# Three weight units get split buffers outside the ring, and the next unit is split whole ahead of the norm

## The chip, the cores and the metric

One core of one Trainium2 chip runs the whole kernel. The metric is the device time of one execution in microseconds (us); the median of three runs of the kernel before is 974.28 us (972.61 to 974.79).

## What is computed

Two small transformer blocks in a row, batch 1, 256 tokens, width 1024, all in float32. Cut to the order of the stages, with the kernel's stage names beside them:

```python
# first block, layer 0: differential attention and Fourier mixing, then a gated feed-forward
h = modulate(rmsnorm(x), shift, scale)
x = x + gate * (mixer(h @ w_in) @ w_out)              # in, out
x = x + gate * swiglu(modulate(rmsnorm(x), ...), w1, w3, w2)   # n_ffn0, ffn0
# first block, layer 1: gated long convolution, layer norm, then a feed-forward
u = a * sigmoid(g)                                    # pw1, with a, g = split(h @ pw1_w + b)
x = x + gate * (silu(layernorm(conv(u))) @ pw2_w + b) # pw2
x = x + gate * swiglu(modulate(rmsnorm(x), ...), w1, w3, w2)   # n_ffn1, ffn1
# second block: a recurrent layer, then attention with shared keys and values
x = x + gate * (rglru(h @ rg_w_in) @ rg_w_out)        # n_rg, rg_in, rg_out
k, v = split(modulate(rmsnorm(x), ...) @ w_kv)        # n_kv, kv
x = x + gate * ((attention(q, k, v) * silu(g)) @ att_w_out)    # att_in, att_out
return rmsnorm(x) * final_norm_g                      # n_last
```

The vectors shift, scale and gate come from products of a single row with wide matrices (ada_w, mod_w_2, kv_mod_w_2). The kernel calls each such product of 1024 columns a job.

## The kernel before, in words

**Three products for one.** Every large product is done in three TensorE passes: weights and activations are each split into a high part (rounded to TensorE's float32r) and the low rest, and the helper `three` (L2059) adds hi x hi, hi x lo and lo x hi (L2061 to L2063).

**Weight units.** All large weights are cut into 124 units of 128 x 2048 values, 1 MB each, in the order in which they are used (`STAGES`, L101; `BASE` gives a stage's first unit, which is out 10, ffn0 14, pw2 55, ffn1 59, rg_out 100, kv 104). A dense stage with 1024 output columns is four units: two halves of the inner dimension for each of two chunks of 512 columns. A unit passes through four hands:
- SyncE loads it into one of six landing buffers (`load_item`, L381), as soon as the low split of the unit six before has been made;
- ScalarE copies it to `w_hi`, its high part (`split_hi`, L688, the operation at L696), when it has landed and when TensorE has used the unit three before, since there are three places (`w_hi[u % N_SPLIT]`). `s_used` counts the used units;
- VectorE subtracts to get the low part (`split_lo`, L1252, the operation at L1257);
- TensorE waits for the low part (`unit_wait`) and multiplies (`half`, L2068: half a chunk, per token tile t of 128 and inner block k).

For some units (`HALVED`, L143) the two split steps are each cut into halves of 1024 columns, so that other work can stand between them (`split_half` L735 with L742, `split_lo_half` L1365 with L1370).

**No planner.** Each engine runs a straight program written out by hand, and the order of its calls is the schedule. Engines meet at semaphores only.

**A seam.** The change touches the place where a dense stage ends and the next norm begins: out to n_ffn0, pw2 to n_ffn1, rg_out to n_kv, att_out to n_last. TensorE (`dense`, L2395) does the first chunk, then of the second chunk token tile 0, then of tile 1 three quarters of the inner dimension. Then it turns the normed tile 0 of the next norm with eight transposes (`turn_tile`, L2096, the operation at L2100), and then does the last quarter. It goes on with the next stage's first chunk (`first_chunk`, L2103), which takes the operand block by block.
VectorE (`dense_residual`, L1651, for which the listing below has the code) runs in this order: low split of the stage's third unit (+2), for out a job's unit 2, low split +3, residual quarters (tile 0 and tile 1 of columns 0 to 511; L1338 and L1339), low split +4 (the first unit of the next stage), the third residual quarter (tile 0, columns 512 to 1023), the mean of squares of tile 0 (L1358), then, when GpSimd has raised it to the power -1/2, the scaling of tile 0 (`tile_normed`, L1363), then the low split of +5 (the second unit of the next stage) in two halves. `tile_operand` (L1377) follows: per block the scaled copy out of PSUM (L1400) and its low part (L1383), the last residual quarter, and tile 1's norm.
ScalarE (`dense_out`, L960) runs high splits +2 (not for pw2 and att_out), +3 and +4, the squares of three residual quarters (`half_squares`, L717, L726), and the high split of +5 in two halves. Its `tile_hi` (L750) makes the other half of the operand's blocks.

**Jobs.** GpSimd loads a job's matrix in four units of 1 MB into two buffers `a_land` (`load_job`, L520, L526), each when VectorE has used the unit two before. VectorE multiplies and adds with two instructions for each unit (`job_units`, L1260, L1271 and L1274). GpSimd also raises the means to -1/2 (`pow_tiles`, L514), loads constants and biases, and stores and loads gate rows (`gate_rows` L535, `load_gate` L554), all in one queue in program order. ScalarE's `job_copy` (L698) waits for a gate's store before it overwrites the rows.

**Space.** Tiles are placed at fixed addresses in an arena. The stretch from `BIG` on is used by one stage after the other.

Of the kernel before, what the change touches and what calls it, by code (L numbers as in the profile page):

```python
# [109 lines left out]

ROW_GROUPS = [
# [31 lines left out]
HALVED = [0, BASE["out"] + 5, BASE["ffn0"] + 2, BASE["pw1"] + 1, BASE["pw1"] + 2, BASE["pw2"] + 5, BASE["ffn1"] + 2, BASE["rg_in"] + 1, BASE["rg_in"] + 2,  # L143
          BASE["rg_out"] + 5, BASE["kv"] + 2, BASE["att_in"] + 6, BASE["att_in"] + 7, BASE["att_in"] + 8, BASE["att_in"] + 9]
# [38 lines left out]
def build(nc, t_in, out):  # L183
    with ExitStack() as ctx:
# [18 lines left out]
        w_land = [place(f"w_land{i}", [P, UNIT], 8 * KB * i) for i in range(N_LAND)]  # L203
        w_hi = [place(f"w_hi{i}", [P, UNIT], (48 + 8 * i) * KB, R32) for i in range(N_SPLIT)]
# [3 lines left out]
        BIG = 116 * KB  # L208
# [287 lines left out]
        def _(pool):  # L496
# [106 lines left out]
            pool.wait_ge(sem("four_y"), 1)  # L603
            pool.dma_start(taps[0:CONV, :], t_in["od_dw_w"][0]).then_inc(sem("conv_in"), 16)
# [82 lines left out]
        def _(act):  # L687
            def split_hi(u, i=None):  # L688

                if u >= UNITS:  # L690
                    return
                n = landing(u)
                act.wait_ge(landed[n % N_LAND], at(32 * (n // N_LAND + 1), i, 32))
                if u >= N_SPLIT:
                    act.wait_ge(s_used, at(u - N_SPLIT + 1, i, 6))
                act.activation(w_hi[u % N_SPLIT][:, :], w_land[n % N_LAND][:, :], ACT.Copy).then_inc(s_hi, 1)  # L696
# [38 lines left out]
            def split_half(u, h):  # L735
# [6 lines left out]
                act.activation(w_hi[u % N_SPLIT][:, cols], w_land[n % N_LAND][:, cols],  # L742
# [211 lines left out]
            head_out(len(ITS) - 1)  # L954
            full_hi("sub", o_full, xT_hi, range(4, HEADS), 4)
# [1932 lines left out]
```

## Time and profile before

| | |
|---|---|
| median of three runs | 974.28 us |
| the profiled execution | 970.08 us, of which the span from first to last instruction is 968.4 |
| mean granted TensorE clock | 0.985 of full speed |
| TensorE matmul | 906.3 us busy, 94% of the span |
| VectorE | 740.0 us, 76% |
| ScalarE | 468.5 us, 48% |
| GpSimd | 136.9 us, 14% |
| DMA | 229.09 MB, 237 GB/s over the span |

Busy times are sums over instructions and can overlap with waits of other engines. The seams lie at about 178 to 220 us (out), 505 to 537 (pw2), 799 to 830 (rg_out) and 941 to 965 (att_out); the ffn loops at about 220 to 393 and 538 to 700. In the views, L12 is line 12 of the kernel, PEld TensorE's load of its stationary operand, and a figure in brackets the engine's idle time right before the instruction, with what released it.

### The profile page before, as it was taken

What the parts mean: (1) busy time and instruction counts of PE and PEld (TensorE: products, weight loads), DVE (VectorE), ACT (ScalarE), POOL (GpSimd) and SP (SyncE); (2) the same over time, 40 slices, a digit from 0 to 9 for tenths busy, and PEclk for the clock granted to TensorE, in tenths of its full rate; (3) what the DMA queues carried; (4) which work ended last, traced back from release to release, by engine and by line L of the source; (5) the groups of instructions that cost most, each with busy time, mean ns of one, the idle gap of its engine ahead of it and who ended that gap; (6) DMA issues with size and microseconds to landing.
All of it is one profiled execution on the core that took longest, in us unless ns stands there. A gap on an engine that the chain in (4) does not pass through costs nothing.

```text
span 968.4 us, 12490 instructions
## 1 busy us (share of the span) xinstructions
PE 906.3 (94%) x4323; PEld 713.0 (74%) x4323; DVE 740.0 (76%) x1075; ACT 468.5 (48%) x782; POOL 136.9 (14%) x204
## 2 busy tenths in 40 slices
PE   3899999989999999899988999999979998999995
PEld 1687766767888888677566788888867776878874
DVE  1598889888777777788678877678698888976674
ACT  2462358554444443553185444434435876545661
POOL 0001130405001310130003210021001110001000
PEclk9999999999999999989999999999989999999998
DMA  9998653559989889456525798898857446695001
GB/s 333 376 360 280 237 195 101 174 196 346 381 282 325 314 286 321 141 195 232 202 88 165 268 351 316 281 333 299 285 172 257 131 164 206 237 367 178 23 23 43
DMA packets 121094, 229.09 MB, mean 237 GB/s; under 512 B 8650, under 2 KB 64684, under 8 KB 121050
## 3 DMA queue, kind: packets, MB, share of 16 engines
q1 hardware_dynamic: 94656, 141.57, 42.4%
q0 software_dynamic: 24224, 86.32, 25.6%
q10 hardware_dynamic: 2170, 0.64, 0.3%
q8 instruction: 24, 0.39, 0.2%
q14 instruction: 20, 0.16, 0.1%
HBM read 227.43 MB, written 1.08 MB: 236 GB/s over the span
## 4 chain that ended last, share of the span: by engine, by line
PE 67%; DVE 16%; issue 6%; ACT 5%; DMA 4%; POOL 1%; SPq 0%; POOLq 0%; ACTq 0%; DVEq 0%
PE bank L2061 19%; PE bank L2063 18%; PE bank L2062 18%; DVE job_sum L1274 2%; DVE w_lo L1257 2%; PE bank L2641 1%; DMA a_land<-ada_w_dram 1%; DMA x<-x_dram 1%; DVE x L1339 1%; DVE w_lo L1370 1%; DMA w_land<-ev_w_in_dram 1%; ACT w_hi L696 1%; DVE tmp L1338 1%; PE bank L2482 1%; PE bank L2142 1%
## 5 line engine op out<-in xcount | busy, mean ns | idle before, releaser
L2061 PE MATMUL bank<-w_hi,xT_hi 128*128 128x512 f32 x800 | 324.3, 405 | 13.3 <-DVE xT_lo L1383 6.5
L2063 PE MATMUL bank<-w_hi,xT_lo 128*128 128x512 f32 x800 | 314.8, 394 | 0.0
L2062 PE MATMUL bank<-w_lo,xT_hi 128*128 128x512 f32 x800 | 314.7, 393 | 0.0
L1257 DVE TENSOR_TENSOR w_lo<-w_land,w_hi 128x2048 fp32r<-128x2048 f32 x109 | 250.0, 2298 | 81.0 <-ACT w_hi L696 80.9
L696 ACT ACTIVATE w_hi<-w_land 128x2048 fp32r<-128x2048 f32 x109 | 208.3, 1915 | 118.7 <-PE bank L2063 109.9
L2061 PEld LDWEIGHTS bank<-w_hi,xT_hi 128*128 128x128 f32 x800 | 152.1, 190 | 55.9 <-issue 19.0
L2063 PEld LDWEIGHTS bank<-w_hi,xT_lo 128*128 128x128 f32 x800 | 151.8, 190 | 33.0
L2062 PEld LDWEIGHTS bank<-w_lo,xT_hi 128*128 128x128 f32 x800 | 152.3, 190 | 28.5
L1274 DVE SCALAR_TENSOR_TENSOR job_sum<-a_land,silu_c,job_sum 128x1024 f32<-128x1024 f32 x126 | 164.0, 1302 | 10.1 <-DMA a_land<-mod_w_dram 4.2
L2061 PE MATMUL bank<-w_hi,hT_hi 128*128 128x512 f32 x176 | 69.9, 397 | 2.9 <-DVE hT_lo L1688 2.8
L2063 PE MATMUL bank<-w_hi,hT_lo 128*128 128x512 f32 x176 | 68.7, 390 | 0.0
L2062 PE MATMUL bank<-w_lo,hT_hi 128*128 128x512 f32 x176 | 68.6, 390 | 0.0
L526 POOL DMA_DIRECT2D a_land<-ada_w_dram x40 | 29.3, 733 | 220.5 <-DVE job_sum L1274 220.5
L989 ACT ACTIVATE silu_g<-bank 128x256 f32<-128x256 f32 x44 | 14.5, 381 | 76.1 <-PE bank L2063 76.1
L993 ACT ACTIVATE hT_hi<-bank 128x512 fp32r<-128x512 f32 x22 | 13.2, 598 | 68.2 <-PE bank L2482 68.2
L2061 PEld LDWEIGHTS bank<-w_hi,hT_hi 128*128 128x128 f32 x176 | 33.0, 188 | 13.9 <-issue 7.5
L2063 PEld LDWEIGHTS bank<-w_hi,hT_lo 128*128 128x128 f32 x176 | 33.0, 188 | 7.1
L526 POOL DMA_DIRECT2D a_land<-mod_w_dram x24 | 17.2, 717 | 147.6 <-DVE job_sum L1274 141.9
L2062 PEld LDWEIGHTS bank<-w_lo,hT_hi 128*128 128x128 f32 x176 | 33.1, 188 | 6.5
L1370 DVE TENSOR_TENSOR w_lo<-w_land,w_hi 128x1024 fp32r<-128x1024 f32 x30 | 36.3, 1218 | 0.4 <-ACT w_hi L742 0.4
L726 ACT ACTIVATE sq_half<-x 128x512 f32<-128x512 f32 x24 | 15.2, 632 | 42.2 <-DVE x L1339 42.2
L1684 DVE TENSOR_TENSOR hid<-silu_g,bank 128x256 f32<-128x256 f32 x44 | 16.5, 417 | 23.3 <-ACT silu_g L989 23.3
(327 smaller groups left out, 1112.0 us busy)
## 6 DMA issues: line engine op xcount, KB each, us to landing
w_land<-ffn_w_dram SPq DMA_DIRECT2D x132, 512.0 KB, 5.6
a_land<-ada_w_dram POOLq DMA_DIRECT2D x40, 1024.0 KB, 6.0
a_land<-mod_w_dram POOLq DMA_DIRECT2D x24, 1024.0 KB, 5.9
w_land<-od_pw_w_dram SPq DMA_DIRECT2D x24, 512.0 KB, 5.2
w_land<-ev_w_in_dram SPq DMA_DIRECT2D x20, 512.0 KB, 11.5
w_land<-ada_w_dram SPq DMA_DIRECT2D x16, 512.0 KB, 10.7
a_land<-kv_mod_w_dram POOLq DMA_DIRECT2D x8, 1024.0 KB, 6.6
w_land<-rg_w_in_dram SPq DMA_DIRECT2D x16, 512.0 KB, 5.2
```

The costliest lines, as they stand in the source:

```text
L526: pool.dma_start(a_land[j % 2][:, :].rearrange("p (k n) -> p k n", k=2), kview(w)[:, 2 * j:2 * j + 2, bass.ds(col, D)]).then_inc(a_landed[ ...
L696: act.activation(w_hi[u % N_SPLIT][:, :], w_land[n % N_LAND][:, :], ACT.Copy).then_inc(s_hi, 1)
L726: act.activation(sq_half[:, n % 2, :], x[:, t, 512 * c:512 * c + 512], ACT.Square, accum_out=ss[:, 2 * t + c:2 * t + c + 1]).then_inc(sem( ...
L989: act.activation(silu_g[:, t, :], bank[t][:, 0:256], ACT.Silu).then_inc(sem("silu_g"), 1)
L993: act.activation(hT_hi[:, :, :].rearrange("p k s -> p (k s)"), bank[6][:, :], ACT.Copy).then_inc(sem("hT_hi"), 1)
L1257: dve.tensor_tensor(w_lo[u % N_SPLIT][:, :], w_land[n % N_LAND][:, :], w_hi[u % N_SPLIT][:, :].bitcast(F32), ALU.subtract).then_inc(s_lo, 1)
L1274: ins = dve.scalar_tensor_tensor(out=job_sum[:, :], in0=w, scalar=silu_c[:, c, n:n + 1], in1=job_sum[:, :], op0=ALU.mult, op1=ALU.add)
L1370: return dve.tensor_tensor(w_lo[u % N_SPLIT][:, cols], w_land[n % N_LAND][:, cols], w_hi[u % N_SPLIT][:, cols].bitcast(F32), ALU.subtract)
L1684: dve.tensor_tensor(hid[:, t, :], silu_g[:, t, :], bank[t][:, 256:512], ALU.mult).then_inc(sem("hid"), 1)
L2061: pe.matmul(dst, hi, whi, start=start, stop=False)
L2062: pe.matmul(dst, hi, wlo, start=False, stop=False)
L2063: return pe.matmul(dst, lo, whi, start=False, stop=stop)
```

## The change

Three units, the first ones of ffn0, ffn1 and kv, are split into places of their own, which lie over space in the stretch from `BIG` on that is out of use then. `PLACE` gives each unit its place. Since these three do not take a place of the ring, the unit behind each takes the place of the unit four before it, so it waits for the same count of used units as the one aside did (`freed`). No unit +5 is cut into halves any more.

VectorE's order in `dense_residual` becomes: low split +2 (for out moved ahead, into the place of a job's unit 1), for out the job's unit 1, low split +3, residual quarter, low split +4, residual quarter, low split +5 whole, third residual quarter, for out one instruction of the job's unit 2, mean and scaling of tile 0, for out the other instruction of unit 2. ScalarE's order becomes high splits +2 (only rg_out; for out it is moved ahead of the last heads' operand), +3, +4, +5 whole, and then the squares. GpSimd gets two waits, until TensorE has used the unit aside, ahead of the loads that go into that space.

```diff
+ASIDE = {BASE["ffn0"]: 0, BASE["ffn1"]: 1, BASE["kv"]: 2}
+def _places():
+    order, places = list(range(N_SPLIT)), []
+    for u in range(UNITS):
+        if u in ASIDE:
+            places.append(N_SPLIT + ASIDE[u])
+            a, b = u % N_SPLIT, (u + 1) % N_SPLIT
+            order[a], order[b] = order[b], order[a]
+        else:
+            places.append(order[u % N_SPLIT])
+    return places
+PLACE = _places()
+def freed(u):
+    return u - N_SPLIT if u - 1 in ASIDE else u - N_SPLIT + 1
...
+        w_hi += [place(f"w_hi_aside{i}", [P, UNIT], BIG, R32) for i in range(3)]
+        w_lo += [place(f"w_lo_aside{i}", [P, UNIT], BIG + o * KB, R32) for i, o in enumerate((31, 17, 29))]
...
             pool.wait_ge(sem("four_y"), 1)
+            pool.wait_ge(s_used, BASE["ffn0"] + 1)
             pool.dma_start(taps[0:CONV, :], t_in["od_dw_w"][0]).then_inc(sem("conv_in"), 16)
...
             load_row("final_g", bias_gate, "final_g_in")
+            pool.wait_ge(s_used, BASE["ffn1"] + 1)
             load_bias(9, ada_b[1:2, 5 * D:6 * D])
...
-                if u >= N_SPLIT:
-                    act.wait_ge(s_used, at(u - N_SPLIT + 1, i, 6))
-                act.activation(w_hi[u % N_SPLIT][:, :], w_land[n % N_LAND][:, :], ACT.Copy).then_inc(s_hi, 1)
+                if u >= N_SPLIT and u not in ASIDE:
+                    act.wait_ge(s_used, at(freed(u), i, 6))
+                act.activation(w_hi[PLACE[u]][:, :], w_land[n % N_LAND][:, :], ACT.Copy).then_inc(s_hi, 1)
...
             head_out(len(ITS) - 1)
+            split_hi(BASE["out"] + 2)
             full_hi("sub", o_full, xT_hi, range(4, HEADS), 4)
...
-                if stage not in ("pw2", "att_out"):
+                if stage == "rg_out":
                     split_hi(BASE[stage] + 2)
                 split_hi(BASE[stage] + 3)
                 split_hi(BASE[stage] + 4)
-                half_squares(after, residual_steps, (0, 1, 2))
                 if stage == "att_out":
-                    half_squares(after, residual_steps, (3,))
+                    half_squares(after, residual_steps)
                 else:
-                    split_halves(BASE[stage] + 5)
+                    split_hi(BASE[stage] + 5)
+                    half_squares(after, residual_steps, (0, 1, 2))
...
             heads_normed(2, 4, HEADS)
-            job_units(3, (1,))
+            split_lo(BASE["out"] + 2)
...
-                if stage != "pw2":
+                if stage not in ("pw2", "out"):
                     split_lo(BASE[stage] + 2)
                 if stage == "out":
-                    job_units(3, (2,))
+                    job_units(3, (1,))
                 split_lo(BASE[stage] + 3)
...
                 residual(0, 0, 0, seen("part", stage, 1))
+                split_lo(BASE[stage] + 4)
                 residual(0, 1, 1, (s_used, BASE[stage] + 2))
-                split_lo(BASE[stage] + 4)
+                split_lo(BASE[stage] + 5)
                 residual(1, 0, 2, seen("part", stage, 2))
+                if stage == "out":
+                    job_units(3, (2,), None, (0,))
                 tile_mean(after, 0, 3)
                 tile_normed(after, 0)
-                unit = BASE[stage] + 5
-                if unit < UNITS:
-                    split_lo_half(unit, 0, half_ready(unit))
-                    split_lo_half(unit, 1, (s_hi, unit + 1)).then_inc(s_lo, 1)
+                if stage == "out":
+                    job_units(3, (2,), None, (1,))
                 return [(1, 1, 3, (s_used, BASE[stage] + 4))]
```

TensorE's program keeps its order; only the place from which it reads a unit changes.

## Rows read from the trace of the kernel before

**Rows 1.** The page's chain that ended last, by engine.
```profile
PE 67%; DVE 16%; issue 6%; ACT 5%; DMA 4%; POOL 1%; SPq 0%; POOLq 0%; ACTq 0%; DVEq 0%
```

**Rows 2.** Busy time by stretch, ffn loop of layer 1: PE, PEld, DVE, ACT, POOL; PEclk, DMA, GB/s.
```profile
538.00:700.00 162.00, 161.90 (x760) 131.34 (x759) 125.61 (x102) 66.20 (x66) 21.51 (x29) 1.00 0.88 308
```

**Rows 3.** TensorE in order of time, out seam: start, us, engine, line, op, [idle <-releaser].
```profile
191.43 0.50 PE L2061 MATMUL bank<-w_hi,xT_hi 128*128 128x512 f32 x1 [0.90 <-DVE w_lo L1257]
...
200.19 1.09 PE L2100 MATMUL bank<-ident,xn 128*128 128x128 f32 x8 [1.63 <-DVE xn L1363]
...
203.55 0.47 PE L2061 MATMUL bank<-w_hi,xT_hi 128*128 128x512 f32 x1 [0.87 <-DVE xT_lo L1383]
```

**Rows 4.** TensorE in order of time, pw2 seam.
```profile
517.82 0.88 PE L2100 MATMUL bank<-ident,xn 128*128 128x128 f32 x6 [1.19 <-DVE xn L1363]
```

**Rows 5.** TensorE in order of time, rg_out seam.
```profile
814.39 1.09 PE L2100 MATMUL bank<-ident,xn 128*128 128x128 f32 x8 [1.14 <-DVE xn L1363]
```

**Rows 6.** VectorE in order of time, out seam.
```profile
178.07 2.60 DVE L1274 SCALAR_TENSOR_TENSOR job_sum<-a_land,silu_c,job_sum 128x1024 f32<-128x1024 f32 x2
...
184.37 2.29 DVE L1257 TENSOR_TENSOR w_lo<-w_land,w_hi 128x2048 fp32r<-128x2048 f32 x1 [1.05 <-ACT w_hi L696]
186.57 2.60 DVE L1274 SCALAR_TENSOR_TENSOR job_sum<-a_land,silu_c,job_sum 128x1024 f32<-128x1024 f32 x2
189.09 2.28 DVE L1257 TENSOR_TENSOR w_lo<-w_land,w_hi 128x2048 fp32r<-128x2048 f32 x1
191.29 0.68 DVE L1338 TENSOR_TENSOR tmp<-bank,gate 128x512 f32<-128x512 f32 x1
...
193.95 2.28 DVE L1257 TENSOR_TENSOR w_lo<-w_land,w_hi 128x2048 fp32r<-128x2048 f32 x1
...
198.35 0.16 DVE L1358 TENSOR_TENSOR ms<-ss 128x1 f32<-128x1 f32 x1 [0.79 <-ACT sq_half L726]
...
199.39 0.75 DVE L1363 TENSOR_SCALAR xn<-x,rstd 128x1024 f32<-128x1024 f32 x1 [0.69 <-POOL rstd L518]
...
202.33 0.73 DVE L1400 TENSOR_SCALAR xfull<-bank,a_col,mcol 128x128 f32<-128x128 f32 x2
```

**Rows 7.** ScalarE in order of time, out seam.
```profile
181.10 0.81 ACT L733 ACTIVATE xT_hi<-o_full 128x256 fp32r<-128x256 f32 x2 [6.02 <-DVE o_full L1322]
...
187.91 1.92 ACT L696 ACTIVATE w_hi<-w_land 128x2048 fp32r<-128x2048 f32 x1 [1.85 <-PE bank L2063]
```

**Rows 8.** VectorE in order of time, pw2 seam.
```profile
517.01 0.75 DVE L1363 TENSOR_SCALAR xn<-x,rstd 128x1024 f32<-128x1024 f32 x1 [0.69 <-POOL rstd L518]
...
519.95 0.73 DVE L1400 TENSOR_SCALAR xfull<-bank,a_col,mcol 128x128 f32<-128x128 f32 x2
```

**Rows 9.** Both engines in order of time, the attention's turned heads.
```profile
170.73 1.04 PE L2285 MATMUL bank<-ident,o_tok 128*128 128x128 f32 x8
...
171.37 0.88 DVE L1322 TENSOR_SCALAR o_full<-bank,a_col 128x256 f32<-128x256 f32 x2 [1.25 <-PE bank L2285]
```

**Rows 10.** TensorE's waits, pw2 seam: who for whom, us in total, times, longest.
```profile
PE bank L2061 <- DVE xT_lo L1383: 1.3, 3, 0.9
```

**Rows 11.** TensorE in order of time, its two longest stops between matmuls.
```profile
494.35 0.47 PE L2061 MATMUL bank<-w_hi,xT_hi 128*128 128x512 f32 x1 [3.41 <-DVE xT_lo L1855]
...
721.74 1.97 PE L2100 MATMUL bank<-ident,xn 128*128 128x128 f32 x8 [3.62 <-DVE xn L1363]
```

**Rows 12.** Busy time by stretch, the columns of rows 2.
```profile
188.00:203.00 15.00, 12.15 (x56) 9.19 (x54) 13.38 (x16) 6.13 (x11) 0.57 (x1) 1.00 0.66 216
495.70:499.00 3.30, 3.30 (x10) 2.60 (x9) 2.80 (x10) 3.14 (x11) 0.00 (x0) 0.50 0.01 5
721.00:727.70 6.70, 5.55 (x17) 4.41 (x18) 5.61 (x14) 4.20 (x15) 0.00 (x0) 0.50 0.48 156
```

**Rows 13.** GpSimd in order of time, start of ffn1.
```profile
535.90 0.72 POOL L544 TENSOR_TENSOR job_rows<-job_rows,row_bias 128x256 f32<-128x256 f32 x1 [3.24 <-DMA row_bias<-mod_b_dram]
...
544.99 0.79 POOL L526 DMA_DIRECT2D a_land<-mod_w_dram  x1 [1.82 <-DVE job_sum L1274]
```

More of the change, by code:

```diff
@@ L142 @@
          ("ao", {"tr": 2 * KT, "hi": 6, "lo": 6}), ("att_out", PRODUCT), ("n_last", RESCALED)]
-HALVED = [0, BASE["out"] + 5, BASE["ffn0"] + 2, BASE["pw1"] + 1, BASE["pw1"] + 2, BASE["pw2"] + 5, BASE["ffn1"] + 2, BASE["rg_in"] + 1, BASE["rg_in"] + 2,
-          BASE["rg_out"] + 5, BASE["kv"] + 2, BASE["att_in"] + 6, BASE["att_in"] + 7, BASE["att_in"] + 8, BASE["att_in"] + 9]
+HALVED = [0, BASE["ffn0"] + 2, BASE["pw1"] + 1, BASE["pw1"] + 2, BASE["ffn1"] + 2, BASE["rg_in"] + 1, BASE["rg_in"] + 2,
+          BASE["kv"] + 2, BASE["att_in"] + 6, BASE["att_in"] + 7, BASE["att_in"] + 8, BASE["att_in"] + 9]
 STEPS_BEFORE = {}
@@ L203, in build @@
         w_land = [place(f"w_land{i}", [P, UNIT], 8 * KB * i) for i in range(N_LAND)]
+        BIG = 116 * KB
         w_hi = [place(f"w_hi{i}", [P, UNIT], (48 + 8 * i) * KB, R32) for i in range(N_SPLIT)]
         w_lo = [place(f"w_lo{i}", [P, UNIT], (72 + 8 * i) * KB, R32) for i in range(N_SPLIT)]
+        w_hi += [place(f"w_hi_aside{i}", [P, UNIT], BIG, R32) for i in range(3)]
+        w_lo += [place(f"w_lo_aside{i}", [P, UNIT], BIG + o * KB, R32) for i, o in enumerate((31, 17, 29))]
         a_land = [place(f"a_land{i}", [P, UNIT], (96 + 8 * i) * KB) for i in range(N_ALAND)]
         job_sum = place("job_sum", [P, D], 112 * KB)
-        BIG = 116 * KB
         xT_hi = place("xT_hi", [P, KT, S], 164 * KB, R32)
@@ L741, in split_half @@
                 cols = slice(UNIT // 2 * h, UNIT // 2 * h + UNIT // 2)
-                act.activation(w_hi[u % N_SPLIT][:, cols], w_land[n % N_LAND][:, cols],
+                act.activation(w_hi[PLACE[u]][:, cols], w_land[n % N_LAND][:, cols],
                                ACT.Copy).then_inc((sem("w_hi_half"), s_hi)[h], 1)
@@ L1256, in split_lo @@
                 dve.wait_ge(s_hi, at(u + 1, i, 6))
-                dve.tensor_tensor(w_lo[u % N_SPLIT][:, :], w_land[n % N_LAND][:, :],
-                                  w_hi[u % N_SPLIT][:, :].bitcast(F32), ALU.subtract).then_inc(s_lo, 1)
+                dve.tensor_tensor(w_lo[PLACE[u]][:, :], w_land[n % N_LAND][:, :],
+                                  w_hi[PLACE[u]][:, :].bitcast(F32), ALU.subtract).then_inc(s_lo, 1)
             def job_units(q, units, i=None, es=range(2)):
@@ L1369, in split_lo_half @@
                 dve.wait_ge(*ready)
-                return dve.tensor_tensor(w_lo[u % N_SPLIT][:, cols], w_land[n % N_LAND][:, cols],
-                                         w_hi[u % N_SPLIT][:, cols].bitcast(F32), ALU.subtract)
+                return dve.tensor_tensor(w_lo[PLACE[u]][:, cols], w_land[n % N_LAND][:, cols],
+                                         w_hi[PLACE[u]][:, cols].bitcast(F32), ALU.subtract)
             def half_ready(u):
@@ L2068, in half @@
             def half(u, j, hi, lo, banks, last=None, ready=None, ts=range(NT), ks=range(4), part=False):
-                wh = w_hi[u % N_SPLIT][:, :].rearrange("p (k n) -> p k n", k=4)
-                wl = w_lo[u % N_SPLIT][:, :].rearrange("p (k n) -> p k n", k=4)
+                wh = w_hi[PLACE[u]][:, :].rearrange("p (k n) -> p k n", k=4)
+                wl = w_lo[PLACE[u]][:, :].rearrange("p (k n) -> p k n", k=4)
                 for t in ts:
@@ L2461, in down @@
                     pe.wait_ge(sem("hT_lo"), at(off + c + 1, i, 2))
-                    wh = w_hi[u % N_SPLIT][:, :].rearrange("p (k n) -> p k n", k=2)
-                    wl = w_lo[u % N_SPLIT][:, :].rearrange("p (k n) -> p k n", k=2)
+                    wh = w_hi[PLACE[u]][:, :].rearrange("p (k n) -> p k n", k=2)
+                    wl = w_lo[PLACE[u]][:, :].rearrange("p (k n) -> p k n", k=2)
                     order = [(k, h, t) for k in range(2) for h in range(2) for t in range(NT)]
```

## Prediction

> **What bounds the kernel now.** Read first the chain that ended last: TensorE holds 67% of it, VectorE 16%, ScalarE 5%, DMA 4% [rows 1]. In an ffn loop TensorE is busy 161.90 of 162.00 us with its clock at 1.00 [rows 2]. So time gained or lost ahead of such a loop is carried through it in full. What the change touches lies at four seams, where a dense stage (out, pw2, rg_out, att_out) ends and a norm begins. There VectorE sets the pace: it splits weights, adds residuals, scales the norm and makes the operands, and TensorE waits for it. At the out seam TensorE waits 0.90 us for a split unit, 1.63 for the normed tile and 0.87 for the first operand [rows 3]. At pw2 it waits 1.19 for the normed tile [rows 4], and rg_out is its twin with 1.14 [rows 5]. Hence I follow VectorE's program order through each seam.
>
> **The out seam.** Old and new order hold the same work. Prices, start to start [rows 6]: a whole low split 2.20 (184.37 to 186.57), a pair of job instructions 2.52 (186.57 to 189.09), so 1.26 for one, a residual quarter 1.33 (two in 191.29 to 193.95). From the start of the third quarter (193.95 + 2.20 = 196.15) to the mean at 198.35 is 2.20, from there to the normed tile 1.04.
> 1. The low split of out+2 takes the place of a job pair at 178.07: 2.29 for 2.60, 0.31 earlier. Its high half goes into ScalarE's idle 6.02 us before 181.10 [rows 7] and costs nothing. Were that gap gone, it would cost at most 1.9.
> 2. VectorE was idle for 1.05 before 184.37, so free at 183.32; now at 183.01, and the moved job pair fills the idle time (its data were in a_land at 178.07). Job to 185.53, low split 187.73, quarter 189.06, split 191.26, quarter 192.59, split 194.79. The third quarter starts at 194.79 instead of 196.15.
> 3. Unit ffn0 needs no place to come free; the second ffn0 unit waits only for what released the first before, at 187.91 [rows 7]. Both high halves are done by about 189.9, ahead of VectorE.
> 4. The mean could start at 196.99, but one job instruction stands in front until 197.38. Normed tile 198.42, transposes 0.80 later (199.39 to 200.19) at 199.22. The second job instruction ends near 200.35, so the operands start there instead of 202.33: **1.98 us gained**. The first operand would be ready at 201.57, and TensorE, which stood ready at 203.55 - 0.87 = 202.68 before and enters the transposes 0.97 earlier, is there at 201.71; the 0.14 is taken back in later waits. I take 2.0; ends 1.3 (0.69 lost if the moved job work meets late data) and 2.3.
>
> **The pw2 and rg_out seams.** No job work moves here, and VectorE is not idle earlier. The split of the second unit of the next stage, 2.20, moves from behind the normed tile to ahead of the third quarter. At pw2 the normed tile goes from 517.01 to 519.21 [rows 8], the transposes from 517.82 to 520.02 [rows 4]. Before, the split covered TensorE's transposes; now nothing does. A first copy follows the first transpose by 0.64 (170.73 to 171.37) [rows 9], so the operands start at 520.66 instead of 519.95: **0.7 us lost**. TensorE's side gives the same: it enters 2.20 later and can shed the 1.3 us that it waited for operands behind [rows 10], which leaves 0.9 at most. For rg_out the rows repeat, another 0.7. Together 1.4 lost; the ends are 0 (the copies found something to cover the transposes) and 4.4 (nothing shed). What is late next is the normed tile itself.
>
> So the three seams sum to -2.0 + 0.7 + 0.7 = -0.6 us, if the clock stays.
>
> **The clock.** TensorE now stands still for 1.19 + 2.20 = 3.39 us at pw2 and 1.14 + 2.20 = 3.34 at rg_out. The trace has two like stops in the middle of work: 3.41 us before 494.35 and 3.62 before 721.74 [rows 11]. After each, the granted clock is 0.50, that is 1.2 GHz in place of 2.4: throughout 495.7 to 499, and throughout 721 to 727.7 [rows 12]. The eight transposes at 721.74 take 1.97 us against 1.09 at 814.39 [rows 5, 11]. The first stretch costs some 3.4/2 = 1.7 us of TensorE's time, the second about 5.55/2 = 2.8. Shorter stops, such as the 1.63 at out, leave the clock at 1.00 [rows 3, 12]. The new stops are nearest to the 3.41 row, so I take 1.7 each; ends 0 and 2.8. At out the new stop is 199.22 - (200.19 - 1.63 - 0.90 - 0.31) = 1.87 us, against 1.63: I take no fall, ends 0 and 1.7. The Trainium skill (TensorE: Matmul & The Clock Gate, "HAM oscillation — how this bites in real kernels") says that stops between bursts of matmuls put the clock back to its lower level, and so speaks against this change; the trace agrees with its two 0.50 rows. The same page ("Part 4: PE-mode transpose") says that transposes do not count as busy time as matmuls do. By that the eight transposes behind the stop at out would lengthen it and the clock would fall there too, another 1.7; the 1.63 us stop with eight transposes behind it and a clock of 1.00 speaks against that, so I leave it out.
>
> **Queues.** GpSimd gets two waits. At ffn0 it reaches the constants only after the job data, when that unit is long used: nothing. At ffn1 it now stays ahead of twelve bias loads until TensorE has used unit ffn1, 18 matmuls behind the second transposes, which I put at some 5.7 us later than the loads began before. So gate rows 9 move from 535.90 to about 541.6 and the next job load from 544.99 to about 549 [rows 13]. ScalarE's next job copy needs the stored gate rows; it comes behind the loop's first 48 matmuls, near 11 us, so a cover of a few us stays. VectorE may wait 1 to 1.5 us for the later job data in the first loop round, where it has slack (125.61 busy of 162) [rows 2]. I take nothing, ends 0 and 2. GpSimd's norm power at n_ffn0 stands behind the third job load and twelve bias loads, which start some 5 us later but end by about 193, before the mean at 197.4. Weight loads are released by the low splits, which come no later than before but for this shift. att_out has no next unit: its order is the same, nothing.
>
> **Sum.** -2.0 + 1.4 + 2 x 1.7 = +2.8 us. The profiled execution took 970.08 (span 968.4) and would take 972.9. The median of the runs is 4.2 above it, so I carry the same 2.8 to 974.28: 977.1. A measurement here tells about 0.2% (1.95 us) from no change.
>
> **Rivals.**
> A, forecast, 0.48: both stops bring the clock down. For it: two of two stops over 3.4 did. Against it: the new ones are 0.02 and 0.07 us shorter than the shortest of these, and the runs of one kernel spread over 2 us. With one stretch of 2.8 and one of 1.7 it is 978.2.
> B, 0.32: the clock holds, or falls at one seam only. 974.28 - 0.6 = 973.7, or 975.4 with one, no change that can be told. For it: the unmeasured gap between stops of 1.63 and 3.41.
> C, faster, 0.12: in the runs at the median (4 us above the profiled one) the out seam's three waits, 3.40 us within 12, themselves bring the clock down, and the new order, with two of the three waits gone, avoids it. That gives -2.0 - 1.7 there, and if pw2 and rg_out hold the clock, 974.28 - 3.7 + 1.4 = 972.0. It decides only where the clock falls behind neither of the two later stops; with one fall it is 973.7 again. Against it: the profile shows 1.00 at out.
> D, 0.08: three low stretches of 2.8: -0.6 + 8.4, 982.1.
> That the change does nothing because splits were never late is excluded at out (0.90 wait on a low split), and at pw2 it is in part the forecast: TensorE did not wait for those splits.
>
> **Numbers.** A is mostly slower by over 0.2%, a fifth of it within; B within; C faster; D slower. Faster 0.12, same 0.38, slower 0.50. The range leaves out most of C and D: from 972.6, where B's no-fall case meets the good end of out (2.3) and of the covered copies, to 980.5, A with stretches of 2.8 (979.3) and some 1.2 of the queue's 2 us.
>
> **What would show it.** Right: the operand copies of n_ffn0 start about 2.0 us earlier relative to the end of attention; a wait of about 3.4 us on the normed tile ahead of n_ffn1's and n_kv's transposes, with the 1.3 us of waits for operands behind them gone; granted clock 0.50 for 3 to 7 us behind both; ffn loops unchanged. Wrong: a normed tile at pw2 less than 2 us later; a clock of 1.00 behind both stops; a wait of ScalarE's job copy for the gate store; or a VectorE wait for job data at out.

## The result, and the profile after

Median of 22 runs each, taken in turns: 976.55 us after the change (971.57 to 980.78) and 973.65 us before (967.84 to 975.67). Round by round the ratio is 1.0044, with a 95% interval of 1.003 to 1.0057: **slower by 0.44%**, that is 4.3 us by the ratio (2.9 to 5.6) and 2.9 us by the medians. Of the executions timed later, one of the kernel before (2325.63 us) and one of kernel b (1321.17 us) stand far outside all others; they count in the medians given below but in none of the ratios.

The page of the kernel after, parts 1 and 4:

```profile
PE 915.2 (93%) x4323; PEld 720.3 (74%) x4323; DVE 740.4 (76%) x1072; ACT 468.5 (48%) x779; POOL 138.4 (14%) x204
PE 70%; DVE 14%; issue 5%; DMA 5%; ACT 4%; POOL 1%; SPq 0%; POOLq 0%; ACTq 0%; DVEq 0%
```

VectorE's busy time is what it was (740.0 before). TensorE does the same 4323 matmuls in 915.2 us, where it took 906.3, and it gained three points of the chain [rows 1] while VectorE lost two. Its work did not grow, so its clock is lower: 0.972 of full speed in the mean, against 0.985. The timed runs show the same: the median of their mean clocks is 0.975 in the 22 runs after and 0.980 in 30 runs of the kernel before. Since the traces show no level but full and half, that is 48.7 us at half clock per run (mean of the runs) against 37.7.

**Read the spans with care.** This profiled execution is the slowest of the 22 after (980.78 us), and its span is 10.7 us over the one of before, more than the change costs. Stretches of half clock lie elsewhere too in this execution: its attention reaches the out seam 4.1 us later already, ahead of anything that moved. So what follows measures each seam between two points of its own, and not the spans.

**The out seam.** TensorE and VectorE in order of time, kernel after (start, us, engine, line, op, idle and releaser):

```profile
185.94 0.47 PE L2091 MATMUL bank<-w_hi,xT_hi 128*128 128x512 f32 x1 [0.55 <-DVE xT_lo L1343]
...
203.31 1.27 PE L2130 MATMUL bank<-ident,xn 128*128 128x128 f32 x8 [2.15 <-DVE xn L1392]
```

```profile
181.52 0.76 DVE L1637 TENSOR_TENSOR o_tok<-o_tok,rstd 128x256 f32<-128x256 f32 x2 [0.92 <-POOL rstd L538]
182.20 2.29 DVE L1286 TENSOR_TENSOR w_lo<-w_land,w_hi 128x2048 fp32r<-128x2048 f32 x1
...
187.17 2.61 DVE L1303 SCALAR_TENSOR_TENSOR job_sum<-a_land,silu_c,job_sum 128x1024 f32<-128x1024 f32 x2
...
202.51 0.75 DVE L1392 TENSOR_SCALAR xn<-x,rstd 128x1024 f32<-128x1024 f32 x1 [0.69 <-POOL rstd L544]
...
204.37 0.72 DVE L1429 TENSOR_SCALAR xfull<-bank,a_col,mcol 128x128 f32<-128x128 f32 x2
...
207.19 0.69 DVE L1367 TENSOR_TENSOR tmp<-bank,gate 128x512 f32<-128x512 f32 x1 [0.65 <-PE bank L2093]
```

The moved pair of job instructions starts at 187.17 without a wait and fills what was idle. TensorE has no listed wait between 185.94 and the stop ahead of 203.31: the 0.90 for a split unit [rows 3] is gone. From VectorE's first moved instruction (178.07 before, 182.20 after) the normed tile comes at 20.31 us instead of 21.32, and the copies start at 22.17 instead of 24.26: 2.09 us gained. Then VectorE waits 0.65 for TensorE, because the eight transposes take 1.27 us and the matmuls behind them 0.63 each in place of 0.39.

**The pw2 and rg_out seams**, the same view:

```profile
525.02 1.97 PE L2130 MATMUL bank<-ident,xn 128*128 128x128 f32 x8 [3.86 <-DVE xn L1392]
...
825.19 1.89 PE L2130 MATMUL bank<-ident,xn 128*128 128x128 f32 x8 [3.32 <-DVE xn L1392]
```

```profile
524.21 0.75 DVE L1392 TENSOR_SCALAR xn<-x,rstd 128x1024 f32<-128x1024 f32 x1 [0.69 <-POOL rstd L544]
526.17 0.73 DVE L1429 TENSOR_SCALAR xfull<-bank,a_col,mcol 128x128 f32<-128x128 f32 x2 [1.21 <-PE bank L2130]
...
529.11 0.69 DVE L1367 TENSOR_TENSOR tmp<-bank,gate 128x512 f32<-128x512 f32 x1 [0.56 <-PE bank L2093]
```

The stops were 1.19 and 1.14 us [rows 4, 5] and are 3.86 and 3.32 now. VectorE has nothing to do behind the normed tile and waits 1.21 us for the first transposed block; later it waits 0.56 more for TensorE's last quarter.

The waits of TensorE at pw2, 510 to 535 (who for whom, us in total, times, longest), answer to [rows 10]; nothing else is left in the list:

```profile
PE bank L2130 <- DVE xn L1392: 4.1, 2, 3.9
```

Busy time by stretch (PE, PEld, DVE, ACT, POOL; then granted clock, DMA share, GB/s), behind the out stop, behind the pw2 and rg_out stops, and in layer 1's ffn loop:

```profile
204.30:207.60 3.30, 3.30 (x10) 2.63 (x9) 2.59 (x9) 2.30 (x8) 0.00 (x0) 0.51 0.40 158
525.00:528.40 3.40, 3.38 (x12) 3.09 (x13) 2.03 (x7) 1.68 (x6) 0.00 (x0) 0.51 0.03 12
825.10:828.60 3.50, 3.41 (x13) 3.02 (x14) 2.18 (x8) 1.80 (x7) 0.00 (x0) 0.53 0.37 129
554.00:716.00 162.00, 162.00 (x761) 131.47 (x761) 123.44 (x102) 66.71 (x67) 20.85 (x26) 1.00 0.91 315
```

The clock goes to half, 1.2 GHz, behind **all three** stops, also behind the 2.15 us at out. The loop is as full as before [rows 2], so nothing that a seam loses comes back there. One more stretch of 3.4 us at half clock lies in this trace at the start of ffn1, 545.6 to 549.0, which the last row leaves out, as do the lengths below. The traces of d, e, f and h have its like there, those of the kernel before, a, b, c and g have not, and b and f have one at the start of ffn0. Kernel f has the old order, so these are not put down to the change. From the transposes of `hid` to rg_out's first matmul the kernel after takes 263.44 us in its trace and the kernel before 261.96.

**Each seam by itself.** Three lengths, between points that every trace has: at out from the start of the heads' last scaling (`o_tok`, x2) to the matmuls of the job sum in ffn0's first chunk; at pw2 from VectorE's first low split of the seam to the first transposes of `hid`; at rg_out from the stage's first matmul to the last transposes of `ao`. From these rows of before and after, and their like in each experiment:

```profile
177.40 0.76 DVE L1608 TENSOR_TENSOR o_tok<-o_tok,rstd 128x256 f32<-128x256 f32 x2 [0.91 <-POOL rstd L512]
217.41 0.64 PE L2142 MATMUL bank<-job_sum,ones 128*32 128x256 f32 x8 [0.56 <-DVE job_sum L1274]
506.71 2.29 DVE L1257 TENSOR_TENSOR w_lo<-w_land,w_hi 128x2048 fp32r<-128x2048 f32 x1 [1.50 <-ACT w_hi L696]
535.91 0.66 PE L2482 MATMUL bank<-ident,hid 128*128 128x128 f32 x4 [1.26 <-DVE hid L1684]
797.87 0.47 PE L2061 MATMUL bank<-w_hi,xT_hi 128*128 128x512 f32 x1 [1.02 <-DVE xT_lo L1925]
939.30 0.66 PE L2775 MATMUL bank<-ident,ao 128*128 128x128 f32 x4
```

```profile
220.19 0.64 PE L2172 MATMUL bank<-job_sum,ones 128*32 128x256 f32 x8 [0.58 <-DVE job_sum L1303]
511.71 2.29 DVE L1286 TENSOR_TENSOR w_lo<-w_land,w_hi 128x2048 fp32r<-128x2048 f32 x1 [1.51 <-ACT w_hi L724]
543.03 0.66 PE L2512 MATMUL bank<-ident,hid 128*128 128x128 f32 x4 [1.26 <-DVE hid L1714]
806.47 0.47 PE L2091 MATMUL bank<-w_hi,xT_hi 128*128 128x512 f32 x1 [1.02 <-DVE xT_lo L1955]
950.04 0.66 PE L2805 MATMUL bank<-ident,ao 128*128 128x128 f32 x4
```

So out is 40.01 before and 38.67 after (-1.34), pw2 29.20 and 31.32 (+2.12), rg_out 141.43 and 143.57 (+2.14). Their sum is +2.92 us. That is the difference of the medians, and lies at the lower edge of the ratio's interval, 1.4 us below its middle.

### The profile page after: what moved, and what is told of

The parts are those of the page before. It is cut to its first block, busy times and chain, and to the rows that moved or that the text cites. A ratio compares the mean times of both kernels' runs of the same rounds, so it can differ in the third digit from the quotient of the medians.

```text
span 979.1 us, 12478 instructions
## 1 busy us (share of the span) xinstructions
PE 915.2 (93%) x4323; PEld 720.3 (74%) x4323; DVE 740.4 (76%) x1072; ACT 468.5 (48%) x779; POOL 138.4 (14%) x204
## 4 chain that ended last, share of the span: by engine, by line
PE 70%; DVE 14%; issue 5%; DMA 5%; ACT 4%; POOL 1%; SPq 0%; POOLq 0%; ACTq 0%; DVEq 0%
PE bank L2091 19%; PE bank L2093 19%; PE bank L2092 19%; DVE job_sum L1303 2%; DMA a_land<-ada_w_dram 2%; DVE w_lo L1286 2%; PE bank L2671 1%; DMA x<-x_dram 1%; PE bank L2130 1%; DMA w_land<-ev_w_in_dram 1%; DVE x L1368 1%; DVE tmp L1367 1%; PE bank L2512 1%; PE bank L2324 1%; ACT w_hi L724 1%
## 5 line engine op out<-in xcount | busy, mean ns | idle before, releaser
L2091 PE MATMUL bank<-w_hi,xT_hi 128*128 128x512 f32 x776 | 314.9, 406 | 8.1 <-DVE xT_lo L1885 3.5
L2093 PE MATMUL bank<-w_hi,xT_lo 128*128 128x512 f32 x776 | 306.0, 394 | 0.0
L2092 PE MATMUL bank<-w_lo,xT_hi 128*128 128x512 f32 x776 | 305.7, 394 | 0.0
L2091 PEld LDWEIGHTS bank<-w_hi,xT_hi 128*128 128x128 f32 x776 | 148.0, 191 | 47.9 <-issue 13.9
L2093 PEld LDWEIGHTS bank<-w_hi,xT_lo 128*128 128x128 f32 x776 | 147.6, 190 | 32.0
L2092 PEld LDWEIGHTS bank<-w_lo,xT_hi 128*128 128x128 f32 x776 | 148.1, 191 | 27.8
L544 POOL TENSOR_TENSOR rstd<-ms,neg_half 128x1 f32<-128x1 f32 x12 | 7.6, 633 | 185.3 <-DVE ms L1388 155.1
## 6 DMA issues: line engine op xcount, KB each, us to landing
w_land<-ada_w_dram SPq DMA_DIRECT2D x16, 512.0 KB, 10.7
```

What stands on the lines that cost most here:

```text
L2091: pe.matmul(dst, hi, whi, start=start, stop=False)
L2092: pe.matmul(dst, hi, wlo, start=False, stop=False)
L2093: return pe.matmul(dst, lo, whi, start=False, stop=stop)
```

## The experiments

The theory on trial: the change is three separate things, an out seam that gains, two seams that lose their cover, and half-clock stretches that the longer stops bring. The table at the end of this section sets each kernel's three lengths against its timed ratio. Kernels a to d were run together, and so were e to h; each group has its own median of the kernel before (974.04 and 972.81 us). Diffs are against the kernel after unless it is said otherwise.

**a. Undo pw2 and rg_out, keep out.**

```diff
-                split_lo(BASE[stage] + 4)
+                if stage == "out":
+                    split_lo(BASE[stage] + 4)
                 residual(0, 1, 1, (s_used, BASE[stage] + 2))
-                split_lo(BASE[stage] + 5)
+                split_lo(BASE[stage] + (5 if stage == "out" else 4))
...
                 if stage == "out":
                     job_units(3, (2,), None, (1,))
+                else:
+                    split_lo(BASE[stage] + 5)
```

> The changed kernel, with VectorE's low split of unit +5 put back behind the normed tile at pw2 and rg_out only (whole, 2.2 us), and low split +4 back behind the second quarter. The out seam, the places aside and GpSimd's waits stay as changed. Theory: the loss is made at these two seams, 0.7 us each of lost cover for the transposes and about 1.5 each of TensorE at half clock, so this kernel keeps only the gain at out and lies 1.4 to 2.0 us below the kernel before (ratio about 0.998), with stops of 1.1 to 1.6 us and a clock of 1.00 at both seams. Rival 1, the loss comes from the new places or from GpSimd's wait at ffn1: it stays at +3 to +4 us (1.003 to 1.004). Rival 2, all of the loss is the clock: same as the theory in time, but the operands at pw2 start no earlier against the first matmul of pw2 than in the changed kernel.

Measured: 972.65 us, ratio 0.9984 (0.9969 to 0.9998). The kernel's TensorE at the out and pw2 seams, and the stretch behind the out stop:

```profile
200.59 1.97 PE L2133 MATMUL bank<-ident,xn 128*128 128x128 f32 x8 [2.15 <-DVE xn L1392]
516.95 1.09 PE L2133 MATMUL bank<-ident,xn 128*128 128x128 f32 x8 [1.19 <-DVE xn L1392]
```

```profile
200.60:203.80 3.20, 3.20 (x12) 2.91 (x13) 2.99 (x7) 1.51 (x6) 0.00 (x0) 0.50 0.74 291
```

At pw2 the stop of 1.19 us is back with transposes of 1.09 us, those of full clock. At out the stop of 2.15 us is there, and the clock falls behind it as in the kernel after. The loss is in the two later seams; the out seam gains by itself.

**b. The reverse: out in its old order, pw2 and rg_out as changed.** The high and low splits of out+2 and the job units stand where they stood, and in the tail:

```diff
-                split_lo(BASE[stage] + 4)
+                if stage != "out":
+                    split_lo(BASE[stage] + 4)
                 residual(0, 1, 1, (s_used, BASE[stage] + 2))
-                split_lo(BASE[stage] + 5)
+                split_lo(BASE[stage] + (4 if stage == "out" else 5))
...
                 if stage == "out":
-                    job_units(3, (2,), None, (1,))
+                    split_lo(BASE[stage] + 5)
```

> The changed kernel with the out seam's order of before (job unit 1 and low split out+2 exchanged back, job unit 2 ahead of low split +3, +5 whole behind the normed tile); pw2 and rg_out as changed. Theory: without the gain of 1.4 to 2.0 at out the loss is about +4.3 us on the kernel before (2 x 2.15), ratio 1.0045, some 1.5 us above the changed kernel. Rival 1 (places and waits lose, the seams' order does not matter): as the changed kernel, within 0.5 us. Rival 2 (all of it the clock): +2.8 us.

Measured: 980.86 us, ratio 1.007 (1.0044 to 1.0097), the slowest of all. TensorE in order of time, and two stretches:

```profile
206.10 1.09 PE L2128 MATMUL bank<-ident,xn 128*128 128x128 f32 x8 [1.67 <-DVE xn L1391]
525.72 1.78 PE L2128 MATMUL bank<-ident,xn 128*128 128x128 f32 x8 [3.87 <-DVE xn L1391]
824.22 1.97 PE L2128 MATMUL bank<-ident,xn 128*128 128x128 f32 x8 [3.30 <-DVE xn L1391]
```

```profile
192.00:212.00 20.00, 16.45 (x74) 12.49 (x72) 18.11 (x25) 8.48 (x17) 2.08 (x5) 1.00 0.69 228
824.00:829.50 5.50, 5.28 (x17) 4.52 (x18) 3.04 (x9) 2.41 (x8) 0.00 (x0) 0.50 0.24 88
```

A stop of 1.67 us at out leaves the clock at 1.00. Behind rg_out the low stretch is a long one here, and the seam costs 2.56 in place of 2.14. The loss, 6.8 us (4.3 to 9.4), is above the expected 4.3. Its seven other runs spent 52.6 us each at half clock in the mean, 14.9 more than the kernel before, so they stood at half clock for longer than one stretch of 3.4 us at each of the two seams makes.

**c. Hold the clock, change nothing else.** TensorE gets matmuls whose result nobody reads, 8, 15 and 14 of them, in the three stops ahead of the transposes:

```diff
             def turn_tile(stage, t, banks):
+                if t == 0 and stage in BUSY:
+                    for _ in range(BUSY[stage]):
+                        pe.matmul(bank[6][:, :], xT_hi[:, 0, 0:P],
+                                  xT_hi[:, 0:2, :].rearrange("p k s -> p (k s)"), start=True, stop=True)
```

> The changed kernel, with matmuls of 512 columns that nobody reads put into TensorE's stops ahead of the transposes: 8 at out, 15 at pw2, 14 at rg_out, at 0.23 us each about 1.8, 3.4 and 3.2 us. They fill the stop and should end at about the time that the normed tile is ready. Theory: the granted clock stays at 1.00 at the three seams, and what is left is -2.0 + 0.7 + 0.7: 0 to -1 us against the kernel before, 3 to 4 us less than the changed kernel. Rival 1: no change to the changed kernel, since the stop costs nothing but its length. Rival 2, the clock is the whole loss: -2.0 us against the kernel before.

Measured: 972.79 us, ratio 0.9994 (0.9973 to 1.0016). TensorE at out and rg_out, and the stretches around out and pw2:

```profile
203.41 1.98 PE L2130 MATMUL bank<-xT_hi 128*128 128x512 f32 x8
205.73 0.44 PE L2143 MATMUL bank<-ident,xn 128*128 128x128 f32 x2 [0.34 <-DVE xn L1393]
...
818.23 1.09 PE L2143 MATMUL bank<-ident,xn 128*128 128x128 f32 x8 [0.17 <-DVE xn L1393]
```

```profile
197.00:212.00 15.00, 14.21 (x65) 10.88 (x64) 13.29 (x26) 5.43 (x19) 2.79 (x7) 1.00 0.78 249
515.00:528.00 13.00, 12.79 (x59) 9.87 (x59) 9.74 (x24) 6.20 (x20) 1.43 (x3) 1.00 0.50 164
```

More work for TensorE, and the loss is gone; the time at half clock per run is 34.0 us, no more than before (37.7). The orders of the other engines are those of the kernel after to the last instruction, so what differs between the two is the clock, and work that nobody waits for. With the clock at 1.00, out stands at -2.07, pw2 at +0.82 and rg_out at +0.74 against before.

**d. Cover the transposes and shorten the stop:** at pw2 and rg_out one half of the moved split ahead of the norm, the other behind it; out as changed.

```diff
-                split_lo(BASE[stage] + 4)
+                if stage == "out":
+                    split_lo(BASE[stage] + 4)
                 residual(0, 1, 1, (s_used, BASE[stage] + 2))
-                split_lo(BASE[stage] + 5)
+                split_lo(BASE[stage] + (5 if stage == "out" else 4))
                 residual(1, 0, 2, seen("part", stage, 2))
...
+                elif BASE[stage] + 5 < UNITS:
+                    split_lo_half(BASE[stage] + 5, 0, (s_hi, BASE[stage] + 6))
                 tile_mean(after, 0, 3)
                 tile_normed(after, 0)
...
+                elif BASE[stage] + 5 < UNITS:
+                    split_lo_half(BASE[stage] + 5, 1, (s_hi, BASE[stage] + 6)).then_inc(s_lo, 1)
```

> As a_old_place, but the low split of +5 at pw2 and rg_out in two halves of 1.1 us, one between the third quarter and the mean (where VectorE waits 0.79 us for the squares), one behind the normed tile (where it covers the transposes). Theory: VectorE saves about 0.85 us at each of the two seams against the order of before, the stop grows only by 0.3 to about 1.5 us and the clock stays: 3.1 to 3.7 us below the kernel before (ratio 0.9965). Rival 1: +3 us, as the changed kernel. A second rival: the mean held back by the half costs what the cover gives, so that it comes out as a_old_place.

Measured: 969.8 us, ratio 0.9956 (0.9938 to 0.9975): **faster than both kernels**. VectorE at pw2 in order of time:

```profile
514.85 1.22 DVE L1399 TENSOR_TENSOR w_lo<-w_land,w_hi 128x1024 fp32r<-128x1024 f32 x1
...
517.01 0.75 DVE L1392 TENSOR_SCALAR xn<-x,rstd 128x1024 f32<-128x1024 f32 x1 [0.69 <-POOL rstd L544]
517.68 1.22 DVE L1399 TENSOR_TENSOR w_lo<-w_land,w_hi 128x1024 fp32r<-128x1024 f32 x1
518.81 0.72 DVE L1429 TENSOR_SCALAR xfull<-bank,a_col,mcol 128x128 f32<-128x128 f32 x2
```

The first half fills most of the wait for the squares that stood before the mean (0.79 at 515.98 in the kernel before), the second still lasts as long as the first transpose and its latency. The copies follow the normed tile by 1.80 us, against 2.94 before [rows 8] and 1.96 after, where VectorE stood idle. The stops are 1.92 and 1.42 us, and the clock is 1.00 at both seams. The gain is 4.3 us; the expected 3.1 to 3.7 lies within its interval.

**g. The new places alone:** the split buffers aside, the earlier release and GpSimd's two waits, with VectorE's order of before (the second unit split whole instead of in halves). The splits of out+2 and the job units go back as in b, and in the tail:

```diff
+                residual(0, 1, 1, (s_used, BASE[stage] + 2))
                 split_lo(BASE[stage] + 4)
-                residual(0, 1, 1, (s_used, BASE[stage] + 2))
-                split_lo(BASE[stage] + 5)
                 residual(1, 0, 2, seen("part", stage, 2))
-                if stage == "out":
-                    job_units(3, (2,), None, (0,))
                 tile_mean(after, 0, 3)
                 tile_normed(after, 0)
-                if stage == "out":
-                    job_units(3, (2,), None, (1,))
+                split_lo(BASE[stage] + 5)
```

> Only the space of the change: the places aside, the earlier release of the split of +5 on ScalarE and GpSimd's two waits, with VectorE in the order of before at all three seams (split +5 whole behind the normed tile). Theory: nothing here is on the path, 0 to -0.5 us against the kernel before (ratio 0.9995 to 1.000), and the first job load of ffn1's loop is some 9 us late without a wait of TensorE. Rival 1: the wait at ffn1 and the later gate store cost 1 us or more (ratio over 1.001).

Measured: 973.03 us, ratio 1.0001 (0.9978 to 1.0025), with stops of 1.65, 0.98 and 1.16 us and lengths of 39.95, 29.15 and 141.39. At the seams buffers and waits cost and bring nothing (0.06 us at most), and the timed ratio shows no cost of over 2.4 us; what the change gains and loses there is the order's. The job load in ffn1 is 4.5 us late against the transposes of `hid`, not the 9 expected. VectorE waits 2.79 us for its data, and TensorE once, 0.63 us at 572.14, for `hid`, which the kernel before did not; that is the most that this trace shows of the waits' price.

**h. d with the clock held at out** (8 unread matmuls there).

> As d_halves, with 8 matmuls that nobody reads in the stop at out. The traces of the changed kernel, a_old_place and d_halves all show a stop of 2.15 us there and 3.4 us at half clock behind it; c_busy shows 1.00. Theory: with the clock held at out it gains another 0.6 to 0.8 us on d_halves, 4.9 to 5.1 us below the kernel before (ratio 0.995). Rival: the fall at out is hidden by VectorE's pace, no difference.

Measured: 970.11 us, ratio 0.9972 (0.9948 to 0.9996). The trace shows what was meant: out at -2.07 and a clock of 1.00. But the time is no better than d's; the intervals overlap widely. Nor do the 12 runs show less time at half clock than d's: 38.6 us in the mean for either. What the clock costs at out (0.7 to 1.0 us by the lengths) is below what this comparison can tell, so that it can be had back is not shown by the time.

**f. The kernel before with the clock held at two stops that it always had,** those of 3.41 and 3.62 us [rows 11], with 14 and 15 unread matmuls.

> The kernel before with matmuls that nobody reads in its two longest stops: 14 ahead of pw2's first matmul, 15 ahead of n_rg's transposes. Theory: the stretch of 6.8 us at half clock behind n_rg cost 2.5 to 3.0 us of TensorE, and VectorE cannot have hidden much of it; the one at pw2's start was hidden, since VectorE and ScalarE set the pace there. So 1.5 to 2.8 us below the kernel before (ratio 0.997 to 0.9985), clock 1.00 behind both. Rival: low stretches in stages that VectorE feeds cost nothing, ratio 1.000.

Measured: ratio 0.9997 (0.9973 to 1.002), medians 974.31 and 972.81: a miss, no gain. TensorE at n_rg:

```profile
727.31 1.09 PE L2113 MATMUL bank<-ident,xn 128*128 128x128 f32 x8 [0.22 <-DVE xn L1364]
729.52 0.47 PE L2062 MATMUL bank<-w_hi,xT_hi 128*128 128x512 f32 x1 [1.12 <-DVE xT_lo L1384]
...
736.35 1.09 PE L2113 MATMUL bank<-ident,xn 128*128 128x128 f32 x8 [0.25 <-DVE xn L1364]
```

The clock is held, and TensorE spends the time in waits for operands instead, 1.12 us for the first. From one tile's transposes to the next it is 9.04 us here and 9.41 in the kernel before, (736.35 less 727.31, and 731.15 less 721.74), so half clock over 6.8 us cost 0.4 there. VectorE is the later engine at that place. Over all runs f spends 26.4 us at half clock, 9.9 less than the kernel before in its group (36.3), and is no faster for it.

**e. All of it:** d, with unread matmuls in all five stops.

> The halves around the norm at pw2 and rg_out, the changed order at out, and unread matmuls in all five stops (8 at out, 6 each at pw2's end and rg_out's end, 14 ahead of pw2, 15 ahead of n_rg). Theory: the gains add: -4.2 (d_halves), -0.7 (out's clock), -2 (n_rg's clock), so about -7 us against the kernel before (ratio 0.993). Rival: as h_halves_busy_out, 0.995.

Measured: 969.37 us, ratio 0.9951 (0.9931 to 0.9971). Faster than the kernel before again, not told apart from d, and less than expected: the share of f is missing, and that of h is small.

The three seams of every trace against the time (us against before; the timed column is ratio and interval times the group's median of before). The last column is the mean time at half clock of all timed runs but the two named above, worked out from each run's mean granted clock, against that of the kernel before (37.7 us for a to d and for the kernel after, 36.3 for e to h; each difference is uncertain by about 2 us):

| kernel | out | pw2 | rg_out | sum | timed, with interval | half clock |
|---|---|---|---|---|---|---|
| after | -1.34 | +2.12 | +2.14 | +2.9 | +4.3 (2.9 to 5.6) | +11.0 |
| a | -1.09 | -0.07 | -0.04 | -1.2 | -1.6 (-3.0 to -0.2) | +1.1 |
| b | -0.06 | +2.14 | +2.56 | +4.6 | +6.8 (4.3 to 9.4) | +14.9 |
| c | -2.07 | +0.82 | +0.74 | -0.5 | -0.6 (-2.6 to 1.6) | -3.7 |
| d | -1.14 | -0.84 | -0.82 | -2.8 | -4.3 (-6.0 to -2.4) | +0.9 |
| g | -0.06 | -0.05 | -0.04 | -0.2 | +0.1 (-2.1 to 2.4) | -1.2 |
| h | -2.07 | -0.84 | -0.88 | -3.8 | -2.7 (-5.1 to -0.4) | +2.3 |
| e | -2.07 | -0.83 | -0.90 | -3.8 | -4.8 (-6.7 to -2.8) | -8.9 |
| f | 0.00 | +0.06 | -0.01 | 0.0 | -0.3 (-2.6 to 1.9) | -9.9 |

In all nine the sum lies within the interval. For the kernels that lose most, after and b, it lies at the near edge: a trace is one execution, and the length of a low stretch differs between them (3.4 or 6.8 us behind rg_out). The last column accounts for most of that. Within the runs of the kernel before, a run with 1 us more at half clock is slower by 0.34 us (30 runs) or 0.38 (35 runs). An estimate from these: the order alone, from c and g, is -2.07 + 0.82 + 0.74 = -0.5 for the kernel after and -0.06 + 0.82 + 0.74 = +1.5 for b; with 0.36 for each of the 11.0 and 14.9 us they come to +3.5 and +6.9, against 4.3 and 6.8 measured. For f the same price would give -3.6, which its interval excludes: the stretches that f takes away are cheap ones.

## Why the prediction was right, by its steps

It forecast 977.1 (972.6 to 980.5) by rival A; measured 976.55. That the number is so close is partly luck. The sum, +2.8, met +2.92 in the traces because two errors cancelled: out gained 1.34 where 2.0 were forecast, and pw2 and rg_out lost 2.12 and 2.14 where 2.4 each were. By the ratio the change costs 4.3, not 2.8; the sum was added to 974.28, the median of three runs, where 22 runs gave 973.65. And the lower end of the range does not follow from what is given for it: 2.3 gained at out and no loss at the copies make 972.0, not 972.6.

- **Out, order.** Predicted: normed tile 0.97 earlier, operands 1.98 earlier. Measured 1.01 and 2.09, and 2.07 of it reaches the loop when the clock is held (c). Right.
- **Out, clock.** This is the step that failed. The prediction put the new stop at 1.87 us and took no fall. The stop was 2.15 us (2.17 in d), the clock fell to half in all three traces with it (after, a, d), and 0.7 to 1.0 us of the gain went (-1.34, -1.09 and -1.14 in place of -2.07). The 0.28 us on the stop stem from TensorE: it came to the stop 1.53 us sooner than before (18.96 us behind VectorE's first moved instruction in place of 20.49), where 1.21 were reckoned. The rule that the prediction set aside, that transposes do not count as busy time (the Trainium skill, TensorE: Matmul & The Clock Gate, "Part 4: PE-mode transpose"), would have given the fall. The traces at out fit it, but do not single it out, since the stop was longer too. The rows on stops ahead of pw2 (last section) speak for it more: there stops of 3.16 to 3.36 us with ordinary matmuls behind them left the clock at 1.00. But those traces also had half clock shortly before the stop, and no run changes what stands behind a stop and nothing else, so what makes 2.15 us enough at out stays open.
- **Pw2 and rg_out, lost cover.** Predicted: the normed tile 2.20 later and 0.7 lost. The transposes came 2.20 later at both (23.47 to 25.67 us behind pw2's first matmul), and c isolates 0.82 and 0.74. TensorE's 1.3 us of waits [rows 10] vanished as said. Right.
- **Pw2 and rg_out, clock.** Predicted: 1.7 each. Measured after less c: 1.30 and 1.40 (1.82 in b, with a 6.8 us stretch). Right in kind and a little too dear. Half of a low stretch was taken; but in it TensorE also stops waiting for operands, as f shows in the extreme, and the runs of the kernel before give 0.34 to 0.38 of it. The stop at pw2 was 3.86, not 3.39, since TensorE came to it 0.47 sooner in this execution: in the trace of before pw2's first matmuls ran at half clock [rows 12], here at full. The stop of 1.19 us of before is 1.67 in f, which has the same order and ran those matmuls at full clock. That both stops bring the clock down was right, but the forecast's ground for it, the row of 3.41 us, was no safe guide: stops of that kind of up to 3.36 us held in other traces, and the stop forecast for rg_out was 3.34.
- **Rivals.** B (clock holds or falls once) is excluded: both fell in both kernels that have the order. C had the mechanism backwards: the new order does not spare out a fall, it brings one. D was right in the count, three falls, and wrong in the length: the stretches in the trace are those of 3.4 us and not of 6.8. In b the one behind rg_out is 6.8 us long.
- **Queues**, taken at 0. GpSimd and VectorE in order of time at the start of ffn1:

```profile
547.79 1.18 POOL L570 TENSOR_TENSOR job_rows<-job_rows,row_bias 128x256 f32<-128x256 f32 x1 [2.56 <-DMA row_bias<-mod_b_dram]
...
554.01 2.71 POOL L679 TENSOR_TENSOR bias_gate<-bias_gate 128x1024 f32<-128x1024 f32 x1
556.68 1.51 POOL L552 DMA_DIRECT2D a_land<-mod_w_dram  x2
```

```profile
552.69 6.19 DVE L1286 TENSOR_TENSOR w_lo<-w_land,w_hi 128x2048 fp32r<-128x2048 f32 x2
...
564.27 0.75 DVE L1300 TENSOR_SCALAR job_sum<-a_land,silu_c 128x1024 f32<-128x1024 f32 x1 [1.24 <-DMA a_land<-mod_w_dram]
```

The loop runs 7.12 us later in this execution (543.03 less 535.91). Less that, gate rows stand at 540.7 (predicted 541.6) and the job load at 549.6 (predicted 549) [rows 13]. VectorE waits 1.24 us for the data, inside the predicted 1 to 1.5, and TensorE does not: it is busy 162.00 of 162 us. In g, with the same two waits, VectorE's wait is 2.79 us, more than predicted, and TensorE waits 0.63 us once; its time is 1.0001 of before.

## What to carry to other kernels

Before work is moved ahead of the step that an engine waits for, ask what it covered where it stood: here a split of 2.20 us hid the transposes, and half of it on either side (d) is the fastest order tried. Price a stop of TensorE with the clock behind it, not by its length alone, and only where TensorE is the later engine; do not take a fall for granted from one stop of like length in the trace before; a few unread matmuls in the stop (c) tell the two parts apart without touching the order. And when the clock's low stretches wander between executions, compare seams between fixed points, leave the spans to the timed runs, and compare the mean granted clock of all runs.

## What the runs showed that was not expected

- A stop of 2.15 or 2.17 us ahead of eight transposes brought the clock down in three of three traces. Stops of 1.63 to 1.67 us at the same place, in the kernel before, b, f and g, left it at 1.00, as did 1.92 and 1.42 in d at pw2 and rg_out.
- The length of a stop does not decide alone. Ahead of pw2's first matmul, with ordinary matmuls behind, every kernel without unread matmuls there has a stop of 3.16 to 3.41 us. Those of 3.16 (after, h), 3.20 (b) and 3.36 (d) left the clock at 1.00; behind 3.40 (a, c) and 3.41 (before) it fell, and in g it fell before the end of a stop of 3.16. Where it held, and in g, a stretch of half clock had ended 1.8 to 5 us ahead of the stop; before, a and c had none in the 50 us ahead of theirs. Which of these matters, no run shows. The stop and the clock behind it, after and then d:

```profile
499.35 0.47 PE L2091 MATMUL bank<-w_hi,xT_hi 128*128 128x512 f32 x1 [3.16 <-DVE xT_lo L1885]
499.30:503.50 4.20, 3.85 (x15) 2.46 (x15) 3.23 (x12) 4.04 (x12) 0.00 (x0) 1.00 0.00 0
494.09 0.47 PE L2096 MATMUL bank<-w_hi,xT_hi 128*128 128x512 f32 x1 [3.36 <-DVE xT_lo L1890]
494.00:498.20 4.20, 3.85 (x15) 2.46 (x15) 3.23 (x12) 4.01 (x13) 0.00 (x0) 1.00 0.36 142
```

  At out 2.15 us, with eight transposes of 1.09 us in all behind it, was followed by half clock in three of three; even both together, 3.24, are less than the 3.36 that held.
- The same half clock over 6.8 us cost 0.4 us at n_rg (f), over 3.4 us 1.3 to 1.4 at pw2 and rg_out.
- GpSimd and VectorE slow each other. Beside GpSimd's 1024-column multiply, two low splits took 6.19 us after (4.49 before), and the multiply 2.71; before, the multiply met four job instructions, which took 6.99 us (5.67 after, beside a smaller instruction of GpSimd's), and took 1.91 itself. The Trainium skill (GPSIMD Engine Reference, "1. Specifications") says that GpSimd shares its path to on-chip memory with VectorE and that instructions with two inputs there contend; these rows agree. It is hidden here; where VectorE sets the pace, 1.3 to 1.7 us is an estimate of its price, from these rows (6.99 less 5.67, 6.19 less 4.49).
